# Three classical and nineteen fast chunks per feed-forward block, one weight split moved to the pool engine

## The diff under test

The groups become 3, 6, 6 and 7 chunks. Three chunks of a block are classical and 19 are fast; the seventh chunk of the last group has hidden tiles of its own (last_hi, last_lo), and its output weights have tiles for seven chunks. The low part of the seventh weight block of each step (part 4 of the split) is made by the pool engine, in two halves, with a semaphore of its own (last_split), and no longer by VectorE. The splits of the token blocks stand at other places: T3 behind the last input unit, B11 and B21 behind the second output unit (before: behind the fourth), T2 and T1 behind the sixth and eighth, B22 and T4 within the first fast step. The clearing of the sums of squares moves to the end of the last group.

```diff
-GROUPS = (4, 6, 6, 6)
+GROUPS = (3, 6, 6, 7)
+PLAIN_UNITS = [(0, 0), (1, 0), (0, 1), (1, 1), (2, 0), (2, 1)]
...
-        BLOCKS = ["T3", "T2", "B11", "B21", "T1", "T4", "B22"]
+        BLOCKS = ["T3", "B11", "B21", "T2", "T1", "B22", "T4"]
...
# TensorE
-                pe.wait_ge(fast_split, split_at(s, slot))
+                if SPLIT_PART[slot] == 4:
+                    pe.wait_ge(last_split, s + 1)
+                else:
+                    pe.wait_ge(fast_split, split_at(s, slot))
...
# ScalarE
             def blocks_between(index, phase, i, q):
 
-                if (i, q) == (0, 3):
-                    act.wait_ge(in_mm, IN_UNIT[phase] + 8)
+                if (i, q) == (0, 1):
+                    act.wait_ge(in_mm, IN_UNIT[phase] + 2 * PLAIN)
                     block_split("B11")
                     block_split("B21")
                 elif (i, q) == (1, 1):
+                    act.wait_ge(block_made, 8 * index + MADE["T2"])
+                    block_split("T2")
+                elif (i, q) == (1, 3):
                     block_split("T1")
-                elif (i, q) == (1, 3):
-                    act.wait_ge(block_lo, 7 * index + BLOCKS.index("T1") + 1)
-                    block_split("T4")
-                elif (i, q) == (2, 1):
-                    block_split("B22")
...
# VectorE
             def fast_low(s, part):
 
+                if part == 4:
+                    return
...
                 def blocks_between(i, q):
-                    if (i, q) == (0, 3):
+                    if (i, q) == (0, 1):
                         block_split(index, "B11")
                         block_split(index, "B21")
                     elif (i, q) == (1, 1):
+                        dve.wait_ge(block_made, 8 * index + MADE["T4"])
+                        block_split(index, "T2")
+                    elif (i, q) == (1, 3):
                         block_split(index, "T1")
-                    elif (i, q) == (1, 3):
-                        block_split(index, "T4")
-                    elif (i, q) == (2, 1):
-                        block_split(index, "B22")
...
# the pool engine
+            def last_low(s):
+
+                pool.wait_ge(fast_hi, 4 * s + 4)
+                for part in (slice(0, width_of(s) // 2), slice(width_of(s) // 2, width_of(s))):
+                    last = pool.tensor_tensor(split_target(in_lo, s, 4)[:, 0, part], split_source(s, 4)[:, 0, part],
+                                              split_target(in_hi, s, 4)[:, 0, part].bitcast(F32), ALU.subtract)
+                last.then_inc(last_split, 1)
...
                     weight_sum(raw[2], raw[2], raw[3], ALU.add, width)
+                    if i:
+                        last_low(s - 1)
...
                     if s:
-                        pool.wait_ge(fast_split, 4 * (s - 1) + 4)
+                        pool.wait_ge(last_split, s)
                     weight_sum(sums[:, 2], raw[1], sums[:, 0], ALU.subtract, width)
+                last_low(N_STEPS * (index + 1) - 1)
```

More of the change, by code:

```diff
@@ L23 @@
 SLOTS = 6
+PLAIN_UNITS = [(0, 0), (1, 0), (0, 1), (1, 1), (2, 0), (2, 1)]
+LAST_K = GROUPS[3]
 NEXT_TILES = {(0, 3): (0, 0), (1, 3): (0, 1), (2, 3): (1, 0), (3, 1): (1, 1)}
@@ L27 @@
 SEVEN = (1, 2)
-assert sum(GROUPS) == FT and max(GROUPS) == SLOTS
+assert sum(GROUPS) == FT and len(PLAIN_UNITS) == 2 * PLAIN
 CHUNK, WINDOW, HD = 64, 128, 64
@@ L45 @@
 IN_CHUNK = {"ffn0": 0, "mix": 30, "ffn1": 39, "ffn2": 69, "pool": 99, "ffn3": 100}
-SPLIT_CHUNK = {"ffn0": 0, "mix": 4, "ffn1": 13, "ffn2": 17, "pool": 21, "ffn3": 22}
-IN_UNIT = {"ffn0": 0, "mix": 8, "ffn1": 26, "ffn2": 34, "ffn3": 42}
+SPLIT_CHUNK = {"ffn0": 0, "mix": PLAIN, "ffn1": PLAIN + 9, "ffn2": 2 * PLAIN + 9, "pool": 3 * PLAIN + 9, "ffn3": 3 * PLAIN + 10}
+IN_UNIT = {"ffn0": 0, "mix": 2 * PLAIN, "ffn1": 2 * PLAIN + 18, "ffn2": 4 * PLAIN + 18, "ffn3": 6 * PLAIN + 18}
 OUT_UNIT = {"ffn0": 0, "mix": 32, "ffn1": 48, "ffn2": 80, "pool": 112, "ffn3": 128}
@@ L130, in split_at, with ends @@
 def split_at(s, slot):
-    return 4 * s + SPLIT_PART[slot]
+    return 3 * s + SPLIT_PART[slot]
 def weight_slot(s, slot):
     return 7 if slot == 5 and s % N_STEPS % 2 else slot
+def ends(fast):
+    return fast % FAST in (5, 11, 18)
 def read_at(fast, which):
-    order = ("low gate", "high up", "high gate") if fast % 6 == 5 else ("low gate", "high gate", "high up")
+    order = ("low gate", "high up", "high gate") if ends(fast) else ("low gate", "high gate", "high up")
     return 3 * fast + order.index(which) + 1
 def copy_at(fast, slot):
-    return 3 * fast + ((0, 2, 4) if fast % 6 == 5 else (0, 4, 2)).index(slot) + 1
+    return 3 * fast + ((0, 2, 4) if ends(fast) else (0, 4, 2)).index(slot) + 1
 def hidden_at(index, g, i, half):
@@ L310, in build @@
         f_out_lo = over("f_out_lo", [P, 2, SLOTS, P], OUT_LO, F32R)
+        last_hi = over("last_hi", [P, TOKENS], arena + 30720, F32R)
+        last_lo = over("last_lo", [P, TOKENS], arena + 33280, F32R)
+        last_out_hi = over("last_out_hi", [P, 2, LAST_K, P], OUT_HI, F32R)
+        last_out_lo = over("last_out_lo", [P, 2, LAST_K, P], OUT_LO, F32R)
         t2a = over("t2a", [P, HALF], OUT_HI + 6144)
@@ L431, in build @@
         values_mm, attn_hi, attn_lo = sem("values_mm"), sem("attn_hi"), sem("attn_lo")
+        last_split = sem("last_split")
         sum_done, fast_hi, fast_split = sem("sum_done"), sem("fast_hi"), sem("fast_split")
@@ L454, in in_bank, with out_bank @@
         def in_bank(phase, u):
-            return 2 * (u % 3) if phase == "ffn0" else 2 * (u % 2)
+            return (0, 2, 4, 0, 2, 0)[u] if phase == "ffn0" else 2 * (u % 2)
         def out_banks(g, i):
             return 2 if (g, i) == (3, 3) else 4
+        def out_bank(g, i, q):
+            return 4 + (q + (g == 3)) % out_banks(g, i)
         def rows_pair(r, i):
@@ L520, in in_free @@
                 s = N_STEPS * FFN_INDEX[phase] + f - PLAIN
-                eng.wait_ge(fast_split, 4 * s + 2)
+                eng.wait_ge(fast_split, 3 * s + 2)
                 eng.wait_ge(sum_done, 4 * s + 4 - tile)
@@ L559, in hidden_block, with hidden_part, out_parts @@
             return f_hi[:, f, cols(half)], f_lo[:, f, cols(half)]
+        def hidden_part(tensor, last, i, half):
+            return tensor[:, i, cols(half)] if i < SLOTS else last[:, cols(half)]
+        def out_parts(gk):
+            return (last_out_hi, last_out_lo) if gk == LAST_K else (f_out_hi, f_out_lo)
         def lower_of(g, i):
@@ L565, in upper_of @@
         def upper_of(g, i):
-            return (pair_even, pair_odd)[i % 2][:, :] if g in SEVEN else t2a[:, :]
+            return (pair_even, pair_odd)[i % 2][:, :] if g in SEVEN else pair_even[:, :]
         def hidden_high_source(g, i):
@@ L870, in xg_ready, with out_unit @@
                 wait(pe, xg_lo_done, 16 * SPLIT_NORM[m] + (16 if half else first_half_count(m)))
-            def out_unit(c, d, group_k, v, half, weights, moving, before_k=lambda k: None, banks=2):
+            def out_unit(c, d, group_k, v, half, weights, moving, before_k=lambda k: None, banks=2, bank=None):
                 wait(pe, out_split, c + 1)
@@ L876, in out_unit @@
                     before_k(k)
-                    last = product(psum[:, 4 + v % banks, 0:HALF], weights[0][:, d % 2, k], weights[1][:, d % 2, k],
-                                   moving[0][:, k, cols(half)], moving[1][:, k, cols(half)], k == 0, k == group_k - 1)
+                    last = product(psum[:, 4 + v % banks if bank is None else bank, 0:HALF], weights[0][:, d % 2, k], weights[1][:, d % 2, k],
+                                   moving[0](k), moving[1](k), k == 0, k == group_k - 1)
                 last.then_inc(out_mm, 1)
             def chained(s, slot, wide, moving, before_k):
-                pe.wait_ge(fast_split, split_at(s, slot))
+                if SPLIT_PART[slot] == 4:
+                    pe.wait_ge(last_split, s + 1)
+                else:
+                    pe.wait_ge(fast_split, split_at(s, slot))
                 at = weight_slot(s, slot)
@@ L975, in ffn @@
                 after = AFTER[phase]
[L976 to L989, removed]
+                for u, (f, half) in enumerate(PLAIN_UNITS):
+                    if f == 0 and index:
+                        xg_ready(m, half)
+                        if half:
+                            norm_mean(m, half)
+                    if index == 3 and u == 1:
+                        pe.wait_ge(x_updated, OUT_UNIT["ffn3"])
+                    if (index, u) == (0, 0):
+                        first_unit()
+                        continue
+                    in_unit(SPLIT_CHUNK[phase] + f, (IN_CHUNK[phase] + f) % 2, in_bank(phase, u), IN_UNIT[phase] + u, half,
+                            between_first(u) if index == 0 else first_mean(m, (1, 4)) if u == 0 and index < 3 else first_mean(m, (0, 0)) if (index, u) == (3, 1) else None, 1 if index or u == 5 else 2)
                 for g, gk in enumerate(GROUPS):
@@ L1020, in ffn @@
```

(118 more changed lines are left out.)

6 lines of the change are left out of this document (3 added, 3 removed).

## The program it belongs to

```python
def swiglu(h, w_gate, w_up, w_down):
    return (jax.nn.silu(h @ w_gate) * (h @ w_up)) @ w_down

for layer in range(DEPTH):
    x = x + 0.5 * swiglu(rms_norm(x, norm_g[layer, 0]), ...)
    x = x + mixer(rms_norm(x, norm_g[layer, 1]))
    x = x + 0.5 * swiglu(rms_norm(x, norm_g[layer, 2]), ...)
y = rms_norm(x, final_norm_g)
```

## Where the time went without the edit

| | before |
|---|---|
| median of 3 runs | 1987.91 us |
| profiled execution, its own time | 1988.24 us |
| its span | 1986.4 us |
| TensorE busy | 1978.6 us (100%) |
| VectorE busy | 1418.2 us (71%) |
| ScalarE busy | 932.5 us (47%) |
| pool engine busy | 964.0 us (49%) |
| granted TensorE clock | 0.999 |

### Profiler output for the unedited kernel

How to read it: one execution, slowest core, us unless ns; L and a number is a source line. 1 busy time by engine, 2 the same in 40 slices (tenths; PEclk the granted TensorE clock), 3 DMA queues, 4 the chain that set the end, 5 groups by cost and what they waited for, 6 DMA issues and landing times. The chain is left out here.

```text
span 1986.4 us, 35197 instructions
## 1 busy us (share of the span) xinstructions
PE 1978.6 (100%) x13462; PEld 1957.5 (99%) x13462; DVE 1418.2 (71%) x2263; ACT 932.5 (47%) x1642; POOL 964.0 (49%) x1043
## 2 busy tenths in 40 slices
PE   9999999999999999999999999999999999999998
PEld 8999999999999999999999999999999999999998
DVE  5778687664766667878766668778767866878665
ACT  6354454543434435445455345454545535455443
POOL 2556666632000055676663336666743355666643
PEclk9999999999999999999999999999999999999999
DMA  6232324323222223232432222323332223232412
GB/s 162 74 86 70 101 70 117 101 58 95 66 64 65 56 73 86 77 95 69 117 102 75 64 65 75 96 80 91 102 109 70 67 57 86 77 99 65 122 38 86
DMA packets 312853, 165.28 MB, mean 83 GB/s; under 512 B 15539, under 2 KB 310271, under 8 KB 312688
## 3 DMA queue, kind: packets, MB, share of 16 engines
q1 hardware_dynamic: 307840, 157.31, 28.4%
q0 software_dynamic: 2672, 4.65, 1.0%
q10 hardware_dynamic: 2176, 1.07, 0.2%
HBM read 159.01 MB, written 4.00 MB: 82 GB/s over the span
## 5 line engine op out<-in xcount | busy, mean ns | idle before, releaser
L2401 POOL TENSOR_TENSOR sums<-in_raw,sums 128x256 f32<-128x256 f32 (+1 forms) x416 | 440.1, 1088 | 12.1 <-DVE in_lo L1751 3.9
L2401 POOL TENSOR_TENSOR sums<-in_raw 128x256 f32<-128x256 f32 (+1 forms) x208 | 179.9, 885 | 429.7 <-DVE in_lo L1751 377.4
L895 PE MATMUL psum<-xg_hi,in_lo 128*128 128x320 f32 x1152 | 356.0, 309 | 0.0
L893 PE MATMUL psum<-xg_hi,in_hi 128*128 128x320 f32 x1152 | 355.9, 309 | 0.0
L894 PE MATMUL psum<-xg_lo,in_hi 128*128 128x320 f32 x1152 | 355.9, 309 | 0.0
L1751 DVE TENSOR_TENSOR in_lo<-in_raw,in_hi 128x1024 fp32r<-128x1024 f32 (+1 forms) x208 | 271.9, 1309 | 42.5 <-ACT in_hi L1306 42.2
L893 PE MATMUL psum<-mix_hi,in_hi 128*128 128x320 f32 x864 | 267.0, 309 | 0.0
L894 PE MATMUL psum<-mix_lo,in_hi 128*128 128x320 f32 x864 | 267.0, 309 | 0.0
L895 PE MATMUL psum<-mix_hi,in_lo 128*128 128x320 f32 x864 | 267.0, 309 | 0.0
L1306 ACT ACTIVATE in_hi<-in_raw 128x1024 fp32r<-128x1024 f32 (+1 forms) x208 | 205.0, 991 | 111.7 <-PE psum L895 111.7
L744 PE MATMUL psum<-xg_hi,in_hi 128*128 128x320 f32 x800 | 252.3, 315 | 0.9 <-DVE in_lo L1792 0.6
(11 more groups left out here) (267 smaller groups left out, 4560.9 us busy)
## 6 DMA issues: line engine op xcount, KB each, us to landing
in_raw<-in_ffn_w_gate SPq DMA_DIRECT2D x87, 512.0 KB, 5.2
in_raw<-in_ffn_w_up SPq DMA_DIRECT2D x86, 512.0 KB, 4.0
in_raw<-in_ffn_w_down SPq DMA_DIRECT2D x64, 384.0 KB, 4.0
out_raw<-in_ffn_w_down SPq DMA_DIRECT2D x32, 384.0 KB, 3.5
out_raw<-in_ffn_w_down SPq DMA_DIRECT2D x32, 256.0 KB, 2.9
in_raw<-in_mix_w_in SPq DMA_DIRECT2D x14, 512.0 KB, 4.6
out<-y_nat SPq DMA_DIRECT2D x5, 512.0 KB, 3.1
in_raw<-in_mix_w_in SPq DMA_DIRECT2D x8, 256.0 KB, 4.5
```

Of the source, the lines that this page charges most:

```text
L893: pe.matmul(dst, w_hi[:, k], v_hi, start=k == 0 and slot in (0, 1, 4), stop=False, skip_group_check=True)
L895: end = pe.matmul(dst, w_lo[:, k], v_hi, start=False, stop=k == wide - 1, skip_group_check=True)
L2401: last = pool.tensor_tensor(to[:, part], a[:, part], b[:, part], op)
```

## On the chip

Run time went up by 1.3%.

The changed kernel takes 2012.79 us in the median of four runs (2011.13 to 2017.38), the kernel before 1987.99 us. The ratio is 1.0129, with a 95% interval of 1.011 to 1.0147. The forecast had been 1998 us and a range of 1990 to 2004 us: the side is right, the time lies outside.

What follows compares the result with a forecast made beforehand. The prediction took TensorE's matmuls to bound the kernel: 1987.9 us, less 7.0 for 48 matmuls fewer, plus 17 for waits behind group 0, gives 1998 us. The range was 1990 to 2004 us, 8 times in 10.

Steps and rivals of the forecast that it cites:

- the side: Whole kernel: slower by over 0.2% at 0.84, within 0.2% at 0.07, faster by over 0.2% at 0.09.
- TensorE bounds the kernel, and 48 matmuls fewer are worth 7 us: Four feed-forward blocks: one classical chunk each turns fast, 4 x 12 matmuls fewer at 0.147 us, 7.0 us gained.
- The subtraction on the pool engine costs nothing and brings nothing: Fast steps: two more pool instructions of about 1.04 us fit into 3.24 us idle; VectorE's relief there buys nothing.
- The wait at the fifth unit: Stage behind group 0: TensorE waits about 4.2 us for the weights' low part in each of four blocks, 17 us.
- 9.4 us: VectorE's queue before the fifth unit: 4.7 to first split's end, updates 0.9, two splits 2.9, update 0.4, low part 0.55.
- Nothing but that wait: The sum for the whole kernel: the only loss counted is the four waits behind group 0, 17 us.
- VectorE then runs nearly full and may cost some tenths more: Stage behind group 0, after the wait: VectorE's load may add some tenths of a us in each block.

Runs made afterwards that it cites:

- the kernel with the shorter splits: The changed kernel in its own order, with three quarters of VectorE's low parts of B11, B21, T1 and B22 left out; 2000.32 us, ratio 1.006.

## Looking back

### Why the forecast had the side right and the time wrong

**The main cause.** The changed kernel is slower (2012.79 against 1987.99 us) because the 16 output units behind group 0 became too short for VectorE. Their matmuls now need 21.1 us in each feed-forward block, and VectorE has about 24 us of work among them (24.0 us, measured with the two splits put back); in the order of the change two block splits stand in front of the low part of the weights that the fifth unit needs. TensorE stands still for 4.4 to 5.0 us there, and its granted clock then falls to 0.50 for 3.0 to 6.2 us. The stage took 115.6 us over the four blocks where the matmuls need 84.5. With the two splits put back behind the fourth unit the kernel took 2000.68 us; with three quarters of VectorE's part of four block splits left out besides, which is 3.6 us less in the stage, 1991.9 us.

**TensorE bounds the kernel, and 48 matmuls fewer are worth 7 us: right.** In a block the input units changed by -14.1 us, the fast groups by +12.4 us and the last output units by +6.7 us, within 0.4 us of what the matmul counts say at 0.147 us. The gain was there and was lost in the one stage.

**The subtraction on the pool engine costs nothing and brings nothing: right.** A fast step takes 12.32 us before and after, with 1.7 us of idle time left on the pool engine. With the subtraction back on VectorE and the rest of the change left as it is, the kernel took 2011.24 us, which the noise does not tell from 2012.79.

**The wait at the fifth unit, forecast at 4.2 us from VectorE's queue: right in kind, too small.** It was 4.4 to 5.0 us. The forecast put 9.4 us between the end of the input units and the weights' low part. It was 11.0 us in the first and third block and 10.5 us in the others; the third unit comes 0.7 us or more late as well, which takes that much off the wait at the fifth. The largest of the missing terms are the two splits. They were taken at 2.90 us, as in the kernel before, where the pool engine sat idle beside them. In the changed kernel they took 3.54, 3.55, 4.12 and 3.55 us in the four blocks, and where they took 4.12 the wait was the longest, 4.97 us. There the pool engine's timeline has no gap from 1145.72 to 1154.60: its differences of the token blocks end at 1150.75 and its first sum of weights follows. Before, four input units lay between the making of the last token block and this stage; now there are two, so this work slides into it. The Trainium skill has this on the page "SBUF — State Buffer", section "SBUF: two separate sides": a VectorE instruction with two inputs in SBUF and a pool instruction that reads SBUF need the same pair of ports, which one of them holds for a whole instruction while the other stands. The trace agrees as far as it can show it, 3.54 to 4.12 against 2.90 us; no run takes the pool engine's work away from beside the two splits alone.

**Nothing but that wait: wrong, and this is the step that failed.** The sum had one term of loss, four waits of 4.2 us, 17 us, and put the matmuls behind each wait at full speed and every other unit at no wait. The loss in the stage was 31.1 us. Of it the profile lists 19.1 us of waits for weights and 2.2 us at the third unit, where the low part of the last hidden tile comes 0.4 to 0.9 us late because only two units of 9 matmuls lie ahead of it. Each of the nine waits costs about 0.24 us more than is listed: at the one listed with 0.45 us the next matmul starts 0.76 us after the one before instead of 0.147, and the one after it is 0.07 us late. That is 2.2 us. The remaining 7.6 us are matmuls at half speed; their starts, 0.27 us apart, add up to 7.7 us over 0.147 each.

**The clock: not in the forecast at all.** The granted clock was 1.00 before the wait of 4.97 us and 0.50 for the 4 us behind it, 1.2 GHz instead of 2.4. With each wait filled by 30 matmuls that nobody reads, the clock stayed at 1.00 and the kernel took 2006.31 us, 6 us less in spite of 17.6 us of added matmuls. This is net: TensorE gives a part of the gain back in new waits for VectorE a few units on. The page "TensorE: Matmul & The Clock Gate" of the Trainium skill says in Part 1 that the clock is at either half or full rate and falls when the engine has been idle. The trace agrees on the two rates, 1.00 and 0.50, and each of the four falls in this stage follows a wait. One more fall, in the second layer's mixer, follows no listed wait. The four runs of the changed kernel spread over 6 us and those of the kernel before over 0.3, and the clock goes the same way: its mean was 0.994 in the shorter two and 0.992 in the longer two. Where the longer two lost it is not shown.

**"VectorE then runs nearly full and may cost some tenths more": too small by far, and hidden by the other loss.** As the change stands, VectorE catches up while TensorE waits. Once the two splits are out of the way the shortage shows: a stage of 25.5 us with VectorE busy for 24 of them, 4.4 us over the matmuls. The kernel before gave the sign of it: VectorE was busy for 25.5 us of its 28.2 us in this stage with six block splits, and the change leaves five of them in a stage that is to be 7 us shorter. Moving a third split behind the tenth unit made it 25.9 us, and 2005.38 us for the kernel. Neither order that was tried saves this change; work would have to leave the stage, and even with 3.6 us of it gone the kernel was slower than before, 1991.9 against 1988 us.

### What to carry to other kernels

When a stage of the bounding engine is made shorter, add up what the in-order helper engine has to do in that stage and compare the sum with the new length; the share of the span (68% here) says nothing about a stage in which it is 94%, as it was here with the two splits put back. Then place each helper instruction by its deadline: what the next unit needs goes before what is needed ten units later. And price a new wait of TensorE of more than 2 us with a slow clock that may follow it, not by its length alone: here that came to 7.7 us over four waits.

### What the runs showed of the hardware

- The granted clock fell to 0.50 after waits of 4.40 to 4.97 us, and in the kernel with the shorter splits also after two of 2.40 and one of 2.98 us, but not after one of 2.55 us; with the third split moved as well it fell after one of 2.58 us. It stayed at 1.00 in the four stages with the splits put back, whose waits were at most 1.75 us each, though TensorE waited up to five times for weights or hidden tiles in one stage. At 2.4 to 2.6 us the length of the wait alone did not decide it.
- The wait that the profile lists for TensorE is smaller than the time lost: a matmul is shown with 0.31 us while the next one normally starts 0.147 us after it, so 0.16 us of each wait hides under the last matmul, and the second one behind it starts another 0.07 to 0.11 us late. With the two splits put back, seventeen waits are listed in the four stages with 14.9 us, and the stages took 20.4 us more than their matmuls need. About 4.3 us of the difference is this; the rest are short delays at other units that are not listed.
- The same two subtractions (128x1280) took 2.90 us beside an idle pool engine in the kernel before. In the third block they took 3.43 us with the splits put back and 4.12 us in the changed kernel, where the pool engine worked all the while; in the other blocks of the changed kernel they took 3.54 and 3.55 us.
